# The first expert's slots given back by two quarters and a half instead of two halves, and the fourth expert's up and down weights asked for in the same parts

### What is the reference?

```python
N_EXPERTS = 32; TOP_K = 2; EXPERT_HIDDEN = 512; D_MODEL = 1024; DEPTH = 2
for l in range(DEPTH):
    ...                                    # attention
    x = x + hier_moe(rms_norm(x, norm_ffn[l]), ...)

def expert_block(args):
    xb, e = args
    hid = jax.nn.silu(xb @ w_gate[e]) * (xb @ w_up[e])
    return hid @ w_down[e]
```

### What does the change do?

The first expert gives its two slots back in three steps: after k = 1, after k = 3 and after k = 7. SyncE asks for the first quarter, the second quarter and then the second half of the fourth expert's up and down weights. A quarter of both matrices together is 1 MB. TensorE waits for 64 instead of 32 on `half_in`, since four transfers raise it.

```diff
-        gu_half = sem("gu_half")
+        gu_quarter = sem("gu_quarter")
...
-            def half_expert(l, e, i, half, landed):
+            def half_expert(l, e, i, half, landed, parts=2):
 
                 s = slot_of(e, i)
                 home = kw(s) if i == 2 else kn(s)
-                n = home.shape[1] // 2
+                n = home.shape[1] // parts
                 rows = slice(half * n, (half + 1) * n)
                 sp.dma_start(home[:, rows, :], weights_of(l * E + e, i)[:, rows, :]).then_inc(landed, 16)
...
-                for half in range(2):
-                    sp.wait_ge((gu_half, gu_done)[half], (l + 1, l * E + 1)[half])
+                for quarter in range(2):
+                    sp.wait_ge(gu_quarter, l * 2 + quarter + 1)
                     for i in (1, 2):
-                        half_expert(l, AHEAD, i, half, (half_in, slot_in[slot_of(AHEAD, i)])[half])
+                        half_expert(l, AHEAD, i, quarter, half_in, 4)
+                sp.wait_ge(gu_done, l * E + 1)
+                for i in (1, 2):
+                    half_expert(l, AHEAD, i, 1, slot_in[slot_of(AHEAD, i)])
...
-            def expert_up(x_cols, gu, b, second_half=None, half_done=None):
+            def expert_up(x_cols, gu, b, second_half=None, quarter_done=None):
...
-                    if k == KD // 2 - 1 and half_done is not None:
-                        m.then_inc(half_done, 1)
+                    if k in (1, 3) and quarter_done is not None:
+                        m.then_inc(quarter_done, 1)
...
                     if e == AHEAD:
-                        pe.wait_ge(half_in, (l + 1) * 32)
+                        pe.wait_ge(half_in, (l + 1) * 64)
                     expert_up(lambda k: xg[q % 2][:, k, SLOTS * j:SLOTS * (j + 1)] if e else first_xg[:, k, :], gu, e % 2, second_half,
-                              gu_half if e == 0 else None).then_inc(gu_done, 1)
+                              gu_quarter if e == 0 else None).then_inc(gu_done, 1)
```

### Where does the old version spend its time?

How to read it: one execution, slowest core, us unless ns; L and a number is a source line. 1 busy time by engine, 2 the same in 40 slices (tenths; PEclk the granted TensorE clock), 3 DMA queues, 4 the chain that set the end, 5 groups by cost and what they waited for, 6 DMA issues and landing times.

```text
span 1261.9 us, 22359 instructions
## 1 busy us (share of the span) xinstructions
PE 957.1 (76%) x9924; PEld 671.6 (53%) x9924; DVE 448.1 (36%) x914; ACT 320.3 (25%) x702; POOL 13.2 (1%) x28
## 2 busy tenths in 40 slices
PE   8999999966666556565799999999655656655566
PEld 6998985443433324333489989864332424333333
DVE  5588763221112121111165887623212111111111
ACT  5468642110101000010164775321010001010001
POOL 1100000000000000000010000000000000000000
PEclk9999999988888888887999999999888888787888
DMA  9953579999999999999998355899999999999996
GB/s 328 369 209 142 210 293 407 426 425 429 425 429 426 427 427 426 429 425 429 397 371 290 123 196 190 345 405 428 427 426 427 427 426 428 425 427 427 426 427 270
DMA packets 60038, 466.67 MB, mean 370 GB/s; under 512 B 4266, under 2 KB 6374, under 8 KB 33570
## 3 DMA queue, kind: packets, MB, share of 16 engines
q1 hardware_dynamic: 58354, 459.64, 88.5%
q0 software_dynamic: 1584, 5.55, 1.5%
HBM read 464.10 MB, written 1.07 MB: 369 GB/s over the span
## 4 chain that ended last, share of the span: by engine, by line
DMA 49%; PE 44%; DVE 2%; ACT 2%; issue 1%; SPq 0%; DVEq 0%
DMA store<-in_w_exp_up_dram 47%; PE psT L926 11%; DMA store<-in_w_in_dram 3%; PE psT L938 3%; PE psA L834 2%; PE psT L834 2%; PE psT L835 2%; PE psT L836 2%; PE psA L835 2%; PE psA L836 2%; PE psS L1098 1%; PE psA L1019 1%; PE psA L1020 1%; PE psA L1021 1%; PE psS L875 1%
## 5 line engine op out<-in xcount | busy, mean ns | idle before, releaser
L926 PE MATMUL psT<-store,hT 128*32 128x256 f32 x2048 | 152.0, 462 | 122.1 <-DMA store<-in_w_exp_up_dram 115.1
L926 PE MATMUL psT<-store,gain_ffn 128*32 128x256 f32 x2048 | 149.4, 456 | 106.4 <-DMA store<-in_w_exp_up_dram 106.3
L2016 DVE TENSOR_TENSOR store<-moe,psT 128x128 f32<-128x128 f32 x64 | 23.9, 374 | 497.2 <-ACT moe L1550 497.2
L926 PEld LDWEIGHTS psT<-store,hT 128*32 128x32 f32 x2048 | 84.3, 132 | 186.9 <-issue 161.9
L926 PEld LDWEIGHTS psT<-store,gain_ffn 128*32 128x32 f32 x2048 | 84.8, 130 | 167.7 <-issue 145.0
L938 PE MATMUL psT<-store 128*32 128x256 f32 x2112 | 128.2, 383 | 58.6 <-DVE store L2018 41.4
L1550 ACT ACTIVATE moe<-psT 128x128 f32<-128x128 f32 x64 | 17.7, 277 | 507.5 <-PE psT L926 507.5
L938 PEld LDWEIGHTS psT<-store 128*32 128x32 f32 x2112 | 64.5, 109 | 124.8 <-DVE store L2018 78.6
L1563 ACT ACTIVATE hT<-psT 32x256 f32<-32x256 f32 x124 | 46.2, 373 | 217.2 <-PE psT L938 216.4
L2033 DVE COPY hT<-psT 32x256 f32<-32x256 f32 x124 | 52.6, 424 | 114.2 <-PE psT L938 113.3
L834 PE MATMUL psA<-hT_hi_r,gate_hi_r 128*128 128x256 f32 x256 | 74.5, 291 | 2.3 <-DVE ring_r L1701 1.1
(11 more groups left out here) (361 smaller groups left out, 1457.9 us busy)
## 6 DMA issues: line engine op xcount, KB each, us to landing
store<-in_w_exp_gate_dram SPq DMA_DIRECT2D x62, 2048.0 KB, 32.9
store<-in_w_exp_up_dram SPq DMA_DIRECT2D x60, 2048.0 KB, 37.6
store<-in_w_exp_down_dram SPq DMA_DIRECT2D x56, 2048.0 KB, 39.1
store<-in_w_in_dram SPq DMA_DIRECT2D x16, 2048.0 KB, 24.6
store<-in_w_exp_down_dram SPq DMA_DIRECT2D x16, 1024.0 KB, 7.9
store<-in_w_out_dram SPq DMA_DIRECT2D x4, 2048.0 KB, 7.7
store<-in_w_exp_up_dram SPq DMA_DIRECT2D x8, 1024.0 KB, 5.0
store<-bias_scratch POOLq DMA_DIRECT2D x2, 2304.0 KB, 15.6
```

The costliest lines, as they stand in the source:

```text
L926: m = pe.matmul(psT[SLOTS * g:SLOTS * (g + 1), b, 0:2 * P], x_cols(k), gu[:, :, k, g * P:(g + 1) * P], start=(k == 0), stop=(k == KD - 1))
L2016: dve.tensor_tensor(hid_rows, by_row(sg[:, :]), by_row(psT[:, e % 2, up_columns(e)]), ALU.mult).then_inc(hid_ready, 1)
```

### What were the times without the change?

| | |
|---|---|
| median of 3 runs | 1264.56 us (1263.44 to 1264.67) |
| profiled execution, its own time | 1263.75 us |
| its span in the profile | 1261.9 us |
| TensorE (PE) busy | 957.1 us, 76% |
| weight loads (PEld) | 671.6 us, 53% |
| VectorE (DVE) / ScalarE (ACT) busy | 448.1 us, 36% / 320.3 us, 25% |
| moved by DMA | 466.67 MB, mean 370 GB/s |
| chain that ended last | DMA 49%, PE 44% |
| mean granted TensorE clock | 0.911 |
| SyncE's requests for the fourth expert's up and down weights, layer 0 | 196.92, 197.29, 198.65, 199.02 us |
| the same, layer 1 | 821.16, 821.53, 822.89, 823.58 us |

### Faster or slower?

Run time stayed within half a per cent, up by 0.18%.

| | before | after |
|---|---|---|
| median of 20 runs each | 1263.78 us (1263.06 to 1264.71) | 1266.41 us (1264.95 to 1267.37) |
| ratio, 95% interval | | 1.0018 (1.0012 to 1.0025) |
| profiled execution: its time, its span | 1263.75, 1261.9 us | 1267.12, 1265.3 us |
| chain that ended last | DMA 49%, PE 44% | DMA 51%, PE 43% |
| mean granted TensorE clock | 0.911 | 0.909 |

The changed kernel is slower by 2.6 us by the medians; the ratio puts it at 0.18%, with 0.12 to 0.25% as its interval. Busy times hardly differ (PE 960.9 us after, 957.1 before). What differs is how the weights arrive.

What follows compares the result with a forecast made beforehand. The prediction took the expert stage as bound by the stream of expert weights. It kept 0.4 to 0.9 us per layer, likeliest 0.6, so 1264.56 - 1.2 = 1263.4 us, range 1261.6 to 1265.3.

Steps and rivals of the forecast that it cites:

- The expert stage is bound by the stream of weights, and what is lost there stays lost.: Expert stage: weights stream at 425 to 429 GB/s; an unasked microsecond is lost unless the queue runs dry again later.
- The first request comes 0.9 us earlier.: First expert's gate and up products: request sent after 16 of 64 products instead of 32, at about 196.0 us.
- The first quarter's 1.05 MB lasts 2.4 us, and the stream is 0.9 us ahead by 199 us.: Hole from 197.0 us, 1.3 us lost per layer: first quarter outlasts the second's wait; 0.9 us ahead in both layers.
- Part of the gain is lost at 221 us, when the queue would run dry before the next request.: Request at 221.09 us, released by unmoved TensorE, brings data at 222.5; stream dry at about 222.0, losing 0.5 us.
- The strongest way to the other side: Four smaller pieces cost 1 us per layer and 0.9 us is lost at 221 us: about 1266.5 us; slower, chance 0.07.

### Why was the prediction wrong?

The forecast was a gain of 1.2 us; the kernel lost 2.6 us. The main cause: the fourth expert's weights, cut into quarters, are made of contiguous runs of 4 KB instead of 8 KB, and the first few hundred of such runs arrive too slowly. From 198 to 202 us the changed kernel got 66 packets of 4 KB per us, 279 GB/s; the kernel before moved 334 GB/s in that stretch and, once its 8 KB packets had started, 393 GB/s from 200 us on. What the earlier request had won was gone by 200 us, and at 203 us the stream was 0.26 MB behind. With its four requests at their old times, but made of 4 KB runs, the kernel before took 1268.58 us against 1263.71.

- *The expert stage is bound by the stream of weights, and what is lost there stays lost.* Right. From 260 to 600 us both kernels move 427 GB/s. With the fourth expert's weights in 4 KB runs and nothing else changed, the stream had moved 0.83 MB less by 208 us, 1.9 us of work, and at the layer's end the mean landing was 2.3 us late. (Each transfer lands in sixteen parts; "mean landing" is the mean of their times, for the last transfer of a layer, counted from the same mean of the last transfer asked for before the change acts.)
- *The first request comes 0.9 us earlier.* Right: 0.86 us, and TensorE's own instructions didn't move.
- *The first quarter's 1.05 MB lasts 2.4 us, and the stream is 0.9 us ahead by 199 us.* This is the step that failed. It took the full rate of 427 GB/s for pieces whose runs had been halved, and carried the gain in request time over into the stream undiminished. The data came only about half a microsecond earlier, and slowly. By 199 us the stream was ahead by (0.115 + 0.274 - 0.107 - 0.188) MB = 0.09 MB, 0.2 us; by 205 us it was 0.22 MB, 0.5 us, behind, or 0.65 us counted with the 0.14 us by which this program runs earlier. At the layer's end the mean landing was 0.7 and 0.6 us late in the two layers instead of 0.4 to 0.9 us early.
- *Part of the gain is lost at 221 us, when the queue would run dry before the next request.* Never put to the test. The stream was late, not early, and the rate from 221 to 224 us was 431 GB/s. It rested on the failed step.
- *The strongest way to the other side*, four smaller pieces that move less efficiently and take longer to issue, at 1266.5 us, named the cause in part, and got a chance of 0.07. Issuing wasn't it: the last two requests weren't later, and with two tiny requests added to the kernel before, six in all, it took 1264.49 us against 1264.03 (ratio 0.9991 to 1.0009, so 1.1 us at most). What is shown to cost is the length of the runs; requests of half the size in 8 KB runs weren't measured. That its 1266.5 us is so near the 1266.41 measured is partly luck: it added 2 us to 1264.56 us, the median of three runs, where twenty give 1263.78, and it counted on a loss at 221 us that didn't come.
- *Asking early* does no harm: with the same quarters, but all asked for where the first half was before, the kernel took 1266.82 us, no better than 1266.41 with the early request. Whether early gains the 0.4 us between them can't be told, as the intervals overlap.

The size: by the medians 2.6 us were lost, in the profiled execution 3.4 us of span. The mean landing gives 0.7 + 0.6 = 1.3 us of these 3.4. What a layer waits for is the last of the sixteen parts, and that was 1.35 and 2.08 us later, 3.4 us in all. The Trainium skill, in "DMA: Bandwidth & Descriptors", section "Why a DMA increments its semaphore by 16 and not by 1", says that a transfer runs on up to sixteen engines that finish independently. The landing records agree: in the kernel before, the sixteen parts of the last piece of layer 0 land 7.2 us apart, in the changed one 8.5 us. That the slow start causes the wider spread isn't shown: in the kernel with two tiny requests, which lost nothing that can be told, the last landing of a layer moved by -0.75 and +1.42 us, and its mean landing by 0.9 us in all. So the 1.3 us and the split of the 3.4 us are one execution's; what is clear of such scatter is the 4 KB runs of all four requests (mean landing 4.6 us later, 1.0022 to 1.0045 by the times).

Open: why the first runs of 4 KB are slow. It isn't that the queue had run dry, as I first held: with the fifth expert's weights in 4 KB runs, sent while the queue still had work, they also came at 58 per us for some 4 us, and at 101 per us after that (1266.45 us against 1264.03). The DMA share was 0.96 in the slow part, with about 0.22 us for a packet against 0.15 us later, so the engines weren't waiting for packets, unless such waiting is counted in a packet's time; no run settles that. Nor is it explained why the kernel with all four requests in 4 KB runs has two slow parts, at 199 and at 203 us, with 397 GB/s between.

### What carries over to other kernels?

In a stream bound by DMA, halving a request to send it sooner also halves its contiguous runs where each partition holds several rows, as here (8 KB to 4 KB); price the first microseconds of the new run length from a trace, not at the steady rate. Time won at the request is time won in the stream only if the data then comes at full rate: sum the GB/s column over some microseconds behind the change. A DMA share near 1 beside a low GB/s (0.95 at 307 GB/s here) means slow packets, not a full rate.

### What did the runs show of the hardware that was not expected?

- 4 KB packets from HBM came at 58 to 66 per us (247 to 279 GB/s) over their first 4 us in layer 0 in four kernels, and where a longer series followed, at 101 per us (415 GB/s) after that. In two of the kernels the DMA share of those 4 us was 0.92 and 0.96, about 0.20 and 0.22 us for a packet, against 0.15 us later. 8 KB packets came at 393 GB/s, 48 per us, once they had started.
- Requests for 64 neighbouring partitions moved 205 to 229 GB/s from 200 to 205 us, at a DMA share of 0.98 to 1.08; four of them in each layer cost 9.7 us over the two layers.
- The sixteen parts of a transfer drift apart over a layer: 2.0 us between first and last at 199 us, 7.2 us at the layer's end in the kernel before. The time goes with the last one: over seven kernels the growth of its landing (0.7 to 10.1 us) and that of the span (0.8 to 10.8 us) differ by 0.7 us at most.
